# Reordering the work at the stage heads of a six-stage transformer kernel: last residual pair, square sums, roots and weight splits

**Trace summary.** One profiled execution on the slowest core, in us unless ns is written; L12 is line 12 of the kernel. 1 busy time (PEld: TensorE's weight loads), 2 busy tenths in 40 slices (PEclk: granted clock), 3 DMA queues, 4 the chain that ended last, 5 costly groups with the idle time before them and its releaser, 6 DMA issues.

```text
span 963.6 us, 20420 instructions
## 1 busy us (share of the span) xinstructions
PE 933.5 (97%) x8864; PEld 880.8 (91%) x8864; DVE 680.3 (71%) x972; ACT 554.4 (58%) x851; POOL 7.6 (1%) x12
## 2 busy tenths in 40 slices
PE   8899999999999999999999999999999999999996
PEld 7888799999999998878999999998899899999896
DVE  6898666866754679966776666348699677698575
ACT  6873466644534578255654444337487666486565
POOL 0000000000000001000000000000000000000000
PEclk9999999999999999999999999999999999999998
DMA  9341115565555433211456655553353235453231
GB/s 331 156 167 65 34 61 190 203 242 199 196 183 211 176 131 135 86 46 46 168 212 233 245 180 175 193 199 134 131 176 131 94 138 191 148 175 133 93 139 74
DMA packets 23145, 149.89 MB, mean 156 GB/s; under 512 B 2576, under 2 KB 2832, under 8 KB 6032
## 3 DMA queue, kind: packets, MB, share of 16 engines
q1 hardware_dynamic: 23056, 148.59, 42.8%
HBM read 147.26 MB, written 1.05 MB: 154 GB/s over the span
## 4 chain that ended last, share of the span: by engine, by line
PE 62%; DVE 23%; ACT 11%; issue 3%; DMA 1%; SPq 0%; DVEq 0%; ACTq 0%
PE bank L1897 8%; PE bank L1898 8%; PE bank L1899 8%; DVE w_lo L276 7%; ACT w_hi L270 4%; PE bank L1920 3%; PE bank L1921 3%; PE bank L1919 3%; PE bank L2122 3%; PE bank L2123 3%; PE bank L2124 3%; ACT act_hi L376 1%; DMA w_raw<-in_w_mix 1%; PE bank L1058 1%; PE bank L571 1%
## 5 line engine op out<-in xcount | busy, mean ns | idle before, releaser
L276 DVE TENSOR_TENSOR w_lo<-w_raw,w_hi 128x1024 fp32r<-128x1024 f32 x256 | 306.2, 1224 | 103.2 <-ACT w_hi L270 102.4
L270 ACT ACTIVATE w_hi<-w_raw 128x1024 fp32r<-128x1024 f32 x256 | 259.4, 1053 | 204.9 <-PE bank L1899 107.2
L1897 PE MATMUL bank<-act_hi,w_hi 128*128 128x256 f32 x704 | 196.4, 279 | 2.4 <-DVE act_lo L382 1.4
L1898 PE MATMUL bank<-act_lo,w_hi 128*128 128x256 f32 x704 | 195.8, 278 | 0.0
L1899 PE MATMUL bank<-act_hi,w_lo 128*128 128x256 f32 x704 | 195.8, 278 | 0.0
L1897 PEld LDWEIGHTS bank<-act_hi,w_hi 128*128 128x128 f32 x704 | 133.4, 189 | 3.3 <-DVE act_lo L382 1.8
L1898 PEld LDWEIGHTS bank<-act_lo,w_hi 128*128 128x128 f32 x704 | 132.2, 188 | 0.0
L1899 PEld LDWEIGHTS bank<-act_hi,w_lo 128*128 128x128 f32 x704 | 132.1, 188 | 0.0
L2122 PE MATMUL bank<-act_hi,w_hi 128*128 128x256 f32 x352 | 100.8, 286 | 4.6 <-DVE w_lo L276 2.3
L1920 PE MATMUL bank<-gated_lo,w_hi 128*128 128x256 f32 x352 | 98.0, 279 | 0.0
L1919 PE MATMUL bank<-gated_hi,w_hi 128*128 128x256 f32 x352 | 98.0, 279 | 0.0
(11 more groups left out here) (372 smaller groups left out, 1995.3 us busy)
## 6 DMA issues: line engine op xcount, KB each, us to landing
w_raw<-in_w_ffn SPq DMA_DIRECT2D x66, 1024.0 KB, 4.8
w_raw<-in_w_mix SPq DMA_DIRECT2D x62, 1024.0 KB, 4.9
small_w<-in_small SPq DMA_DIRECT2D x2, 1280.0 KB, 7.5
w_raw<-in_w_mix SPq DMA_DIRECT2D x8, 256.0 KB, 6.3
x_res<-in_x_channels SPq DMA_DIRECT2D x4, 256.0 KB, 5.9
probs<-in_w_mix SPq DMA_DIRECT2D x2, 512.0 KB, 7.5
probsT<-in_w_mix SPq DMA_DIRECT2D x1, 1024.0 KB, 11.8
mem<-in_mem_channels SPq DMA_DIRECT2D x1, 1024.0 KB, 6.9
```

Source lines behind the costliest of these rows:

```text
L270: self.nc.scalar.activation(hi, self.piece(self.raw_slot(g), p), ACT.Copy).then_inc(self.hi_ready, 1)
L276: self.nc.vector.tensor_tensor(lo, self.piece(self.raw_slot(g), p), hi.bitcast(fp32), ALU.subtract).then_inc(self.lo_ready, 1)
L1897: TE.matmul(o, hi[:, w], HI[:, k, :], start=(k == 0 and x == 0), stop=False)
L1898: TE.matmul(o, hi[:, w], LO[:, k, :], start=False, stop=False)
```

**Timings so far.**

- time, median of 3 runs: 966.12 us (965.17 to 966.33)
- the profiled execution, its own time: 965.45 us
- span of the profiled execution: 963.6 us
- TensorE matmuls (PE) busy: 933.5 us, 97% of the span
- VectorE (DVE) busy: 680.3 us, 71%
- ScalarE (ACT) busy: 554.4 us, 58%
- chain that ended last, by engine: PE 62%, DVE 23%, ACT 11%, issue 3%, DMA 1%
- start of the ffn, mix1, ffn, mix2, mix2 that follow the first mix1: near 150, 332, 471, 660 and 809 us

**Reference program.**

```python
def first_block(x, ...):
    for l in range(DEPTH):                       # DEPTH = 2
        h = rms_norm(x, attn_norm_g[l])
        pa, pb, pc = split_sizes(h @ w_in[l], (A_PROJ, B_PROJ, C_PROJ))
        ya = rwkv7_mixer(pa, ...); yb = dilated_mixer(pb, cos_b, sin_b); yc = mla_mixer(pc, ...)
        x = x + jnp.concatenate([ya, yb, yc], axis=-1) @ w_out[l]
        h = rms_norm(x, ffn_norm_g[l])
        x = x + (jax.nn.silu(h @ ffn_w_gate[l]) * (h @ ffn_w_up[l])) @ ffn_w_down[l]
    return rms_norm(x, final_norm_g)

def second_block(x, mem, ...):
    for layer in range(DEPTH):
        h = rms_norm_2(x, norm_g[layer])
        ...                                      # stick-breaking, block and memory attention, gated
        x = x + jnp.einsum('btc,cd->btd', mixed, w_out[layer])
    return rms_norm_2(x, final_norm_g)

def reference(x, ...):
    return second_block(first_block(x, ...), mem_2, ...)
```

**Patch.** It changes the order of calls in the heads and tails of the stages; the operations, their sizes and their number stay as they are. In the tails `hi` of the last pairs stands ahead of some `squares`, `x_add` of pair 2 stands ahead of a split, and `lo` of pair 3 ahead of the first split of chunk N+1. After an ffn or the first mix2 the last two square sums are done in the tail rather than in the next head. In the heads of mix1 of layer 1 and of mix2, `spread` stands between chunks 0 and 1. In the ffn, `root`, `inverse` and the first gates come one or two chunks later. In the first mix2 the roots and reciprocals of its two norms are placed among the splits.

```diff
@@ stage_mix1, tensor
             proj(pe, 0)
-            proj(pe, 1, (0, 1))
             norm.spread(pe, banks[0])
-            proj(pe, 1, (2, 3))
+            proj(pe, 1)
             proj(pe, 2)
@@ stage_mix1, scalar
         after.squares(act, 0)
         st.split_hi(act, N, 0)
         after.hi(act, 1)
+        st.split_hi(act, N, 1)
         after.squares(act, 1)
-        st.split_hi(act, N, 1)
         after.hi(act, 2)
+        after.hi(act, 3)
+        st.split_hi(act, N + 1, 0)
         after.squares(act, 2)
-        st.split_hi(act, N + 1, 0)
-        after.hi(act, 3)
         after.squares(act, 3)
 
     @block.vector
@@ stage_mix1, vector, head
         ch = Chain(K, dve, "dve_step")
         if layer:
             st.split_lo(dve, 1, 1)
-            norm.square_sum(dve, 2)
-        norm.square_sum(dve, 3)
-        if layer == 0:
+        else:
+            norm.square_sum(dve, 3)
             st.split_lo(dve, 2, 0)
         ch.post(V.tensor_scalar(MU1[:, :], prm(Q_MU, 0, 9), -1.0, 1.0, ALU.mult, ALU.add), "params")
         ch.post(V.tensor_scalar(HALF[:, :], prm(Q_W0, 0, 4), 0.5, None, ALU.mult), "params")
@@ stage_mix1, vector, head
         ch.sync("params")
         norm.inverse(dve)
         if layer:
+            evacuate(dve, 0)
             st.split_lo(dve, 2, 0)
-            evacuate(dve, 0)
             st.split_lo(dve, 2, 1)
         else:
             st.split_lo(dve, 2, 1)
@@ stage_mix1, vector, tail
         after.x_add(dve, 1, banks[1])
         st.split_lo(dve, N, 0)
         after.lo(dve, 1)
+        after.x_add(dve, 2, banks[2])
         st.split_lo(dve, N, 1)
-        after.x_add(dve, 2, banks[2])
         after.lo(dve, 2)
         after.x_add(dve, 3, banks[3])
         after.square_sum(dve, 1)
+        after.lo(dve, 3)
         st.split_lo(dve, N + 1, 0)
-        after.lo(dve, 3)
 
     @block.gpsimd
     def _(pool):
@@ stage_ffn, scalar and vector
         for i in range(1, N - 1):
             st.split_hi(act, i + 1, 0)
             st.split_hi(act, i + 1, 1)
-            if i == 2:
+            if i == 3:
                 norm.root(act, banks[0])
+            elif i == 4:
                 silu(act, 0)
-            if i == 3:
                 gated_hi(act, 0)
-            if i % 2 == 1 and 3 <= i < DOWN:
+                silu(act, 1)
+            elif i == 5:
+                gated_hi(act, 1)
+                silu(act, 2)
+            elif i % 2 == 1 and 7 <= i < DOWN:
                 silu(act, i // 2)
-            elif i % 2 == 0 and 4 <= i <= DOWN:
+            elif i % 2 == 0 and 6 <= i <= DOWN:
                 gated_hi(act, i // 2 - 1)
         after.hi(act, 0)
         after.squares(act, 0)
-        st.split_hi(act, N, 0)
         if layer == 1:
             after.scaled_squares(act, 0)
+        st.split_hi(act, N, 0)
         after.hi(act, 1)
+        st.split_hi(act, N, 1)
+        after.hi(act, 2)
         after.squares(act, 1)
-        st.split_hi(act, N, 1)
+        after.squares(act, 2)
+        after.hi(act, 3)
+        after.squares(act, 3)
+        st.split_hi(act, N + 1, 0)
         if layer == 1:
             after.scaled_squares(act, 1)
-        after.hi(act, 2)
-        after.squares(act, 2)
-        st.split_hi(act, N + 1, 0)
-        after.hi(act, 3)
-        after.squares(act, 3)
 
     @block.vector
     def _(dve):
         ch = Chain(K, dve, "dve_step")
         st.split_lo(dve, 1, 1)
         for i in range(1, N - 1):
-            if i == 3:
-                up_sb(dve, ch, 0)
-            elif i % 2 == 1 and 5 <= i < DOWN:
+            if i == 5:
+                up_sb(dve, ch, 1)
+                gate_sb(dve, 2)
+            elif i % 2 == 1 and 7 <= i < DOWN:
                 gate_sb(dve, i // 2)
-            elif i % 2 == 0 and 4 <= i <= DOWN:
+            elif i % 2 == 0 and 6 <= i <= DOWN:
                 up_sb(dve, ch, i // 2 - 1)
             st.split_lo(dve, i + 1, 0)
             st.split_lo(dve, i + 1, 1)
             if i == 1:
                 norm.square_sum(dve, 2)
                 norm.square_sum(dve, 3)
-            elif i == 2:
+            elif i == 3:
                 norm.inverse(dve)
                 gate_sb(dve, 0)
-            elif i == 3:
+            elif i == 4:
+                up_sb(dve, ch, 0)
                 gate_sb(dve, 1)
                 gated_lo(dve, 0)
-            elif i % 2 == 0 and 4 <= i <= DOWN:
+            elif i == 5:
+                gated_lo(dve, 1)
+            elif i % 2 == 0 and 6 <= i <= DOWN:
                 gated_lo(dve, i // 2 - 1)
         after.x_add(dve, 0, banks[0])
         after.lo(dve, 0)
         after.x_add(dve, 1, banks[1])
         st.split_lo(dve, N, 0)
         after.lo(dve, 1)
+        after.x_add(dve, 2, banks[2])
         st.split_lo(dve, N, 1)
-        after.x_add(dve, 2, banks[2])
         after.lo(dve, 2)
         after.x_add(dve, 3, banks[3])
         after.square_sum(dve, 1)
+        after.lo(dve, 3)
+        after.square_sum(dve, 2)
+        after.square_sum(dve, 3)
         st.split_lo(dve, N + 1, 0)
-        after.lo(dve, 3)
-        if layer == 1:
-            after.scaled_sum(dve, 1)
 
 
 def stage_mix2(K, block, c, layer, norm, after, second, out):
@@ stage_mix2, tensor
     @block.tensor
     def _(pe):
         proj(pe, 0)
-        proj(pe, 1, (0,))
         norm.spread(pe, banks[0])
-        proj(pe, 1, (1, 2, 3))
-        proj(pe, 2, (0,))
+        proj(pe, 1)
         if layer == 0:
             norm.scaled_spread(pe, banks[1])
-        proj(pe, 2, (1, 2, 3))
+        proj(pe, 2)
         proj(pe, 3)
         stick_scores(pe, 0)
         proj(pe, 4, (0,))
@@ stage_mix2, scalar, head
         st.split_hi(act, 1, 1)
         if layer == 0:
             norm.scaled_squares(act, 2)
+            norm.root(act, banks[0])
             norm.scaled_squares(act, 3)
             st.split_hi(act, 2, 0)
-            norm.root(act, banks[0])
             st.split_hi(act, 2, 1)
+            st.split_hi(act, 3, 0)
             norm.second_root(act)
+            st.split_hi(act, 3, 1)
         else:
             norm.root(act, banks[0])
             st.split_hi(act, 2, 0)
             st.split_hi(act, 2, 1)
-        st.split_hi(act, 3, 0)
-        st.split_hi(act, 3, 1)
+            st.split_hi(act, 3, 0)
+            st.split_hi(act, 3, 1)
         st.split_hi(act, 4, 0)
         st.split_hi(act, 4, 1)
         stick_abs(act, 0)
@@ stage_mix2, scalar, tail
         after.squares(act, 0)
         if layer == 0:
             st.split_hi(act, N, 0)
-        after.hi(act, 1)
-        after.squares(act, 1)
-        if layer == 0:
+            after.hi(act, 1)
             st.split_hi(act, N, 1)
-        after.hi(act, 2)
-        after.squares(act, 2)
-        if layer == 0:
-            st.split_hi(act, N + 1, 0)
+            after.hi(act, 2)
+            after.squares(act, 1)
+            after.squares(act, 2)
             after.hi(act, 3)
             after.squares(act, 3)
+            st.split_hi(act, N + 1, 0)
         else:
+            after.hi(act, 1)
+            after.squares(act, 1)
+            after.hi(act, 2)
+            after.squares(act, 2)
             after.squares(act, 3)
             after.hi(act, 3)
             after.root(act, banks[4])
@@ stage_mix2, vector, head
     def _(dve):
         ch = Chain(K, dve, "dve_step")
         st.split_lo(dve, 1, 1)
-        norm.square_sum(dve, 2)
-        norm.square_sum(dve, 3)
         if layer == 0:
+            norm.scaled_sum(dve, 1)
             norm.scaled_sum(dve, 2)
+            norm.first_inverse(dve)
             norm.scaled_sum(dve, 3)
             st.split_lo(dve, 2, 0)
-            norm.first_inverse(dve)
             norm.scaled_mean(dve, banks[1])
             st.split_lo(dve, 2, 1)
             norm.second_inverse(dve)
+            st.split_lo(dve, 3, 0)
             evacuate(dve, 0)
+            st.split_lo(dve, 3, 1)
             evacuate(dve, 1)
         else:
             norm.inverse(dve)
+            evacuate(dve, 0)
             st.split_lo(dve, 2, 0)
-            evacuate(dve, 0)
             st.split_lo(dve, 2, 1)
             evacuate(dve, 1)
-        st.split_lo(dve, 3, 0)
-        st.split_lo(dve, 3, 1)
+            st.split_lo(dve, 3, 0)
+            st.split_lo(dve, 3, 1)
         evacuate(dve, 2)
         st.split_lo(dve, 4, 0)
         evacuate(dve, 3)
@@ stage_mix2, vector, tail
         if layer == 0:
             st.split_lo(dve, N, 0)
             after.lo(dve, 1)
-            st.split_lo(dve, N, 1)
         after.x_add(dve, 2, banks[6])
         if layer == 0:
+            st.split_lo(dve, N, 1)
             after.lo(dve, 2)
         after.x_add(dve, 3, banks[7])
         after.square_sum(dve, 1)
         if layer == 0:
+            after.lo(dve, 3)
+        after.square_sum(dve, 2)
+        after.square_sum(dve, 3)
+        if layer == 0:
             st.split_lo(dve, N + 1, 0)
-            after.lo(dve, 3)
         else:
-            after.square_sum(dve, 2)
-            after.square_sum(dve, 3)
```

**Outcome.** Run time went down by 2.2%.

The changed kernel takes 946.21 us (median of 8 runs, 945.73 to 947.13), beside 966.35 us before: the ratio is 0.9776, with a 95% interval of 0.9755 to 0.9798. That is 20.1 us less, where 7.5 us were forecast. The two profiled executions took 965.45 and 947.13 us, with spans of 963.6 and 945.3 us; the 18.3 us between these spans is what the traces can account for.

A forecast was written before the change was run, and what follows sets the result against it. TensorE was taken as the bound, busy 933.5 of 963.6 us, so only idling at five later heads could return: 9.4 - 1.5 = 7.9 us, taken as 7.5, giving 958.6 us, range 955.8 to 963.2.

The forecast's parts named there:

- the mechanism at the stage heads: Five later stage heads: reordering lets act_lo, sums, root and reciprocal come earlier, so most of TensorE's 9.4 us of waits go.
- The step that failed: Two feed-forward stages away from their heads: TensorE runs without a wait, so only its idling at five later heads can return.
- The sum of the waits: Five later stage heads: 9.4 us of TensorE waits, less 1.5 us expected to remain, gives 7.9 us.
- the waits for act_lo: Stage heads: act_lo comes some 2 us earlier, more than the 0.7 to 1.2 us waited, so 4.2 us go.
- the 0.9 and 1.0 us: Heads of second mix1 and second mix2: these waits go, as root and reciprocal start over 3 us earlier.
- 1.5 us were to remain: Head of the first mix2: of 3.3 us of waits (w_lo 2.3, squares 1.0), about 1.5 us stay.
- The allowance for waits in the mixing chains: Mixing chains: waits may grow when TensorE arrives earlier; a little allowed, taking the gain from 7.9 to 7.5 us.
- The way to be slower: Three heads: sums delay chunk 1's first split by about 2 us; with the mixing chains, time ends at about 969 us.

**Why the prediction was wrong.**

The time fell by 20.1 us, to 946.21 us; 7.5 us were forecast, to 958.6 us, in a range that ended at 955.8 us. The direction and the mechanism at the stage heads were right; the size was not, and two causes share the gain. In the profiled executions, 18.3 us apart, 10.5 us are waits of TensorE that went (idle 30.1 to 19.6 us), and 7.8 us are the same 8,864 matmuls taking less busy time. Of these 6.7 us lie in the second feed-forward stage (ffn), which went from 188.5 to 180.5 us, of which 1.2 us were waits; in the kernel before its matmuls started 118 ns apart from chunk 4 on, in the changed one 113.

**The step that failed: that the two feed-forward stages run without a wait away from their heads, and that the change can therefore return only idle time.** The list of TensorE's waits in the kernel before had a row of 1.0 us in two waits for w_lo, the low half of the split weights, at the projections of the ffn. It was left out of the sum. Each is a wait of 0.5 us at chunk 4, the fifth weight chunk of the stage, as VectorE's split of this chunk stood behind the norm's reciprocal and the first gate operations. By itself it is small, but after it TensorE can go on with its matmuls 118 ns apart in place of 113 ns until the stage ends, which costs about 6 us a stage. A wait of 0.7 us for act_lo in chunk 0 can do the same, by the times of the runs that had this wait alone. In the profiled execution of the kernel before it happened at chunk 4 of the second ffn: 852 matmuls in 100 us, beside 885 in the first. The change takes both waits away in both stages, and all 8 runs of the new kernel lie between 945.7 and 947.1 us. In 25 runs the kernel before fell on three levels, near 960, 966 and 971.5 us, which are read as none, one and two slow stages. The three runs that the forecast went by were all on the middle one.

The slow distance is not all of the miss. The seven runs on the lowest level have a median of 960.5 us, so by these times 14.3 of the 20.1 us come without it, still about twice the forecast. The traces show 10.5 us as waits that went and 1.1 us as less busy time outside the second ffn; the rest of the 14.3 us is not accounted for.

The runs show the part of the slow distance from both sides. With the old order of the gates put back in the new kernel, the wait at chunk 4 returned and the four runs took 948.0, 953.4, 954.2 and 960.1 us. With the new order of the gates alone the old kernel took 959.2 us (median), but four of ten runs were slow, since the wait in chunk 0 was still there. Without the transpose behind the spread (the matmuls that sum the squares over the partitions), and with no wait added in the ffn, the new kernel ran both stages at the slow distance and took 958.2 us. Traffic of the other engines does not set the distance: in the slow ffn of the kernel before, TensorE did 45 matmuls in 5 us at a DMA share of 0.92 and at 0.43, and in the fast one 47 at 0.92 and at 0.50.

| orders | gates old | gates new |
|---|---|---|
| the rest old | 966.15 us (25 runs) | 959.24 us (10) |
| the rest new | 953.81 us (4) | 946.21 us (8) |

These are medians over a mix of levels. On the lowest level alone the four are 960.5 us (7 runs), 958.7 (6), 948.0 (1) and 946.2 (8).

**The sum of the waits: 7.9 us forecast, 10.5 measured.** That the waits for act_lo would go was right; all 4.2 us did, and the last pair came 2.0 to 2.5 us earlier, counted from the stage's first matmul, where some 2 us were said. In the second mix1 and the second mix2 the 0.9 and 1.0 us went as said, with the reciprocal 3.4 and 3.3 us earlier. In the first mix2, 1.5 us were to remain, and 0.4 us did: the split of chunk 2 stands behind the reciprocal and the sums, as expected, but its first half ended at 661.26 us and TensorE got to chunk 2 at 661.31, so no wait for w_lo was left. That is luck, with 0.05 us to spare. The 1.0 us at chunk 4 were not counted. The allowance for waits in the mixing chains that might grow had the wrong sign in the second mix1: there the wait of line 821's matmul, in the mixing chain, for a projection from VectorE went from 1.5 to 0.5 us, perhaps since root and reciprocal start earlier. These three are 1.1, 1.0 and 1.0 us; in the first mix1 the same wait grew by 0.5 us, which makes 2.6 us, the gap between 7.9 and 10.5.

**The way to be slower**, that the sums ahead of chunk 1's first split make it late by about 2 us at three heads, did not come. In the first mix2 the sums took 1.48 and 0.42 us ahead of that split, and TensorE waited for no split there; it waited 0.4 us for the sums themselves.

**What to carry to other kernels.**

On an engine that is busy all the time, count its instructions in equal stretches before trusting its busy share: two stretches of 100% here differed by 4% in matmuls. A short wait in a long, otherwise unbroken row of matmuls is to be priced by what follows it, not by its length. And where repeated runs of one kernel fall on levels a fixed step apart, look for a stage that has two paces before forecasting from one profile.

**What the runs showed of the hardware.**

In the ffn stages matmuls of 256 columns, each with its own weight load of 128 columns, started at one of two distances from each other, 113 and 118 ns, at a granted clock of 1.00 in both, and kept it for up to 169 us. A wait of 0.5 or 0.7 us ended in either, by the traces: fast after both in the first ffn of the old kernel, slow after 0.5 us in its second ffn and after 0.7 us in the second ffn of the old kernel with one more transpose later in the stage. By the times of the runs, the old kernel, with two such waits per ffn, had 27 of its 50 ffn stages slow in 25 runs and 11 of 16 in the 8 others; with the wait in chunk 0 alone it was 5 of 20, with that at chunk 4 alone 4 of 8, and with neither none of 16. The spread of the sums (four matmuls of one column, two longer ones) without a transpose behind it left both stages slow in all ten runs, by their times. It does not always do so: in the heads of the second mix1 and of both mix2, where no transpose follows it, 13 of the 18 spreads in the six traces were followed by the slow distance and 5 by the fast one. With the transpose the distance stayed what it was in all ten traced ffn stages that have it, fast in nine and slow in the one that came in slow. With one more transpose behind the wait at chunk 4, 17 stages of 20 were slow. What in TensorE sets the distance, and why a wait ends one way or the other, is not settled by these runs.
